# A two-layer diffusion trunk on one core: the context's even layer ahead, the latents' even layer between the context's expert steps

## The chip, the cores and the metric

The kernel runs on one NeuronCore of a Trainium2 chip. The metric is the device time of one execution in microseconds; the median of three runs is shown for the kernel before.

## What is computed

512 tokens of width 1024 in float32: 256 context tokens (tiles 0 and 1 of 128 rows) and 256 latent tokens (tiles 2 and 3). Layer 0 is an even layer (attention), layer 1 a gated DeltaNet; each is followed by PEER, a mixer that fetches experts from tables. adaLN vectors, computed from `c` and `c_ctx`, modulate each part. Cut to what matters:

```python
for l in range(2):
    mx = split(silu(c) @ ada_w[l] + ada_b[l], 6); mc = split(silu(c_ctx) @ ada_w[l] + ada_b[l], 6)
    hx = rms(x) * (1 + mx[1]) + mx[0];            hc = rms(ctx) * (1 + mc[1]) + mc[0]
    if l == 0:  # even: context queries see context keys alone, latent queries see both
        ox = even_out(q(hx), k=cat(k(hc), k(hx)), v=cat(v(hc), v(hx)))
        oc = even_out(q(hc), k(hc), v(hc))
    else:
        ox = deltanet(hx, hc)
    x = x + mx[2] * ox
    x = x + mx[5] * peer(rms(x) * (1 + mx[4]) + mx[3])
    if l == 0:
        ctx = ctx + mc[2] * oc
        ctx = ctx + mc[5] * peer(rms(ctx) * (1 + mc[4]) + mc[3])

def peer(t):  # per token: 8 heads, each picks 16 of 16384 experts
    q = t @ wq; top 16 of q1 @ k1, top 16 of q2 @ k2, top 16 of their 256 sums -> e, gate
    return sum(gate * gelu(u[e] . t) * v[e])
```

The context needs nothing of the latents in layer 0, neither in attention nor in PEER. The latents need the context's keys and values of the even layer, and nothing of the context's PEER.

## The kernel before, in words

Five engine programs and the SP queue run side by side and meet at semaphores; the order on each is the order in which the functions are called at the end of the file. `Pipe` hands PSUM banks from TensorE (PE) to a reader and back, two banks each.

All four tiles go through every stage together:

1. **adaLN of layer 0** (`pe_ada`, L294; `dve_ada`, L312): 12 chunks of 512 columns, each a 2 MB load into one of the two halves of `wbuf`, then eight k-tiles of matmul with two rows of output.
2. **Even layer**: norm and transposes (L368 to L418), input projection (`pe_lin`, L431), latents and heads (`dve_heads`), attention (`pe_attn`, L642 to L660) in 48 units, a unit being one head map of one query tile; the 24 units of the context have 256 keys and those of the latents 512. Behind each fourth unit stands a chunk of adaLN of layer 1, 12 in all. Then the output projection (L431) and the residual.
3. **PEER of layer 0**: norm, query projection (`pe_query`, L798, 16 blocks), then 32 steps, one for each tile and head. A step has 16 slots. In each slot POOL issues two gathers of 128 rows of 4 KB (L828), one from table u for this step and one from table v for the step before; DVE multiplies the u rows with the tokens (L941) and, one piece per slot, does the routing for the step after next (`dve_route`, L850 to L902); ACT builds a diagonal matrix of weights (L973); PE multiplies it with the v rows (L1004, two halves of 512 columns). The rings `uring` and `vring` have eight places each. `vring` is `wbuf`. PE sums a tile in a pair of banks, and there are two pairs.
4. **DeltaNet** (`pe_dn` and its likes), output projection, residual.
5. **PEER of layer 1** for the latents alone: 16 steps.

The SP queue loads 48 weight chunks of 2 MB in the order of use, each as soon as its half of `wbuf` is free. `pe_peer` sets what the PE program holds in the expert stage:

```python
for k_ in range(TOPK):
    if k_ == 1 and n + 2 < steps:
        pe_keyscores(l, n + 2)
    if n:
        ...
        nc.tensor.wait_ge(v_land[m % RING], 16 * (m // RING + 1))
        nc.tensor.wait_ge(diag_done, m + 1)
        for half in range(2):
            last = nc.tensor.matmul(yb[half][:, :], diag[:, m % 4, :], ...)
        last.then_inc(v_read, 1)
```

Of the kernel before, what the change touches and what calls it, by code (L numbers as in the profile page):

```python
# [16 lines left out]
P = 128  # L17
# [16 lines left out]
WCH = 512  # L34
ADA_C = 12
N_PARAM = 6
# [13 lines left out]
_at = 0  # L50
for _n, _w in (("ident", 128), ("ones", 128), ("blk", 128), ("incl", 384), ("strict", 256),
               ("lvl", 2 * 128 * len(LEVELS)), ("iota", 16), ("cosA", 64), ("sinA", 64), ("cosB", 32), ("sinB", 32)):
    CONST[_n] = (_at, _w)
    _at += _w
CONST_W = _at

W_ADA0, W_EVIN, W_ADA1, W_EVOUT, W_WQ0, W_DNIN, W_DNOUT, W_WQ1, W_END = 0, 12, 16, 28, 30, 34, 42, 44, 48
# [38 lines left out]
class Pipe:  # L98
# [6 lines left out]
    def open(self, pe):  # L105
        if self.opened >= 2:
            pe.wait_ge(self.free, self.opened - 1)
        self.opened += 1
        return self.banks[(self.opened - 1) % 2]
# [8 lines left out]
    def take(self, eng):  # L118
        self.read += 1
        eng.wait_ge(self.full, self.read)  # L120
        return self.banks[(self.read - 1) % 2]
# [6 lines left out]
def build(nc, x, ctx_in, cT, ada_b, wstream, small, consts, keysT, w_uq, w_ukv, conv_w, w_ab,  # L128
          peer_u0, peer_v0, peer_u1, peer_v1, out, stop=9):
    with ExitStack() as es:  # L130
# [9 lines left out]
        hT = sb("hT", [P, KD, TOK])  # L140
        htok = sb("htok", [P, NT, D])
        wbuf = sb("wbuf", [P, 2, KD, WCH])
        bc = sb("bc", [P, 4, 2, D])
        cst = sb("cst", [P, CONST_W])
# [9 lines left out]
        SCR = 18432  # L154
        scr = sb("scr", [P, SCR])

        def k(name):
            o, w = CONST[name]
            return cst[:, o:o + w]
# [5 lines left out]
        ident, ones = k("ident"), k("ones")  # L165


        c_ld, p_ld, ctx_ld = sem("consts_landed"), sem("params_landed"), sem("streams_landed")
        ab_ld = [sem(f"ada_bias_landed{i}") for i in range(2)]
        row_ready = Signal(sem("mod_row_ready"))  # L170
        row_st = [sem(f"mod_row_stored{i}") for i in range(2)]
        bc_ld = sem("mod_vectors_landed")
        vec_free = Signal(sem("mod_vectors_free"))
        w_ld = [sem(f"w_landed{i}") for i in range(2)]
# [4 lines left out]
        ps = Pipe(bank[4:6], sem("scores_full"), sem("scores_free"))  # L179
        po = Pipe(bank[6:8], sem("po_full"), sem("po_free"))  # L180
        silu_in, silu_ready = Signal(sem("silu_exp")), Signal(sem("silu_ready"))
# [18 lines left out]
        mark = {}  # L200
        mods = nc.dram_tensor("mods_scratch", (2, 2, 6 * D), F32, kind="Internal").ap()

        xn = scr[:, 4096:8192].rearrange("p (t d) -> p t d", t=NT)
        junk = scr[:, 8192:9216]
# [12 lines left out]
        g = Region(scr)  # L219
        z = g.get(NT * ZW).rearrange("p (t c) -> p t c", t=NT)  # L220
        qkb = g.get(NT * 8 * QK96).rearrange("p (t g c) -> p t g c", t=NT, g=8)
        kvb = g.get(NT * 768).rearrange("p (t c) -> p t c", t=NT)
        bcx = bc[:, 1:3].rearrange("p v s d -> p (v s d)")
        qbT = bcx[:, 0:2048].rearrange("p (h t) -> p h t", h=MH)
        kbT = bcx[:, 2048:4096].rearrange("p (h t) -> p h t", h=MH)
        tmpv = g.get(2048)
        modbuf = scr[:, g.at:g.at + 2048].rearrange("p (s r c) -> p s r c", s=2, r=2)
        mrow, mbias = modbuf[:, 0], modbuf[:, 1]
        wuq_sb = g.get(768).rearrange("p (k c) -> p k c", k=2)
        wukv_sb = g.get(768)  # L230
        cT3 = tmpv[:, 0:3 * TOK].rearrange("p (b t) -> p b t", b=3)
        prob = tmpv[:, 0:1024].rearrange("p (s n) -> p s n", s=2)
# [52 lines left out]
        def pe_ada(l, c):  # L285

            if (l, c) == (0, 0):
                silu_ready.take(nc.tensor)
# [1521 lines left out]

STOP = 9


def _shape_constants():
# [78 lines left out]
```

## Time and profile before

| what | value |
|---|---|
| median of 3 runs | 3517.91 us (3513.59 to 3520.06) |
| the profiled execution | 3516.96 us, span 3514.9 us |
| mean granted TensorE clock | 0.945 |
| PE, DVE, ACT, POOL busy | 78%, 57%, 20%, 47% |
| moved by DMA | 920.68 MB |

The page puts the work in 40 slices of 88 us. In the expert stages (slices 8 to 22 and 33 to 39) the DMA digits are 9 and some 405 GB/s move; everywhere else they are lower. A busy PE in the page is not PE at its peak, since matmuls are pipelined.

### The profile page before, as it was taken

Reading aid. Unit: us, or ns where it says so; the run is one execution under the profiler, and the core shown is the slowest. Engines: PE = TensorE matmul, PEld = TensorE weight load, DVE = VectorE, ACT = ScalarE, POOL = GpSimd, SP = SyncE. Lnnn points to the kernel's source line nnn. Section 1 sums busy time; section 2 is a strip of 40 time slices with the busy share of each in tenths; the row PEclk is TensorE's granted clock in tenths of the full one; section 3 lists DMA queues with packets and bytes.
Section 4 is the critical chain, followed back from the end, with each engine's and each line's share of the span. In section 5 each row is a group of like instructions: output and inputs, shape, how many; then the busy total and the mean of one; then the engine's idle time right before and its main releaser. Section 6 shows DMA issues by size and latency. Waiting matters only on the chain.

```text
span 3514.9 us, 26017 instructions
## 1 busy us (share of the span) xinstructions
PE 2726.1 (78%) x8236; PEld 1257.9 (36%) x8236; DVE 1988.9 (57%) x4559; ACT 699.3 (20%) x1537; POOL 1662.4 (47%) x1680
## 2 busy tenths in 40 slices
PE   7999978677777777777777799766664867777777
PEld 1343434322222222222222364455664532222223
DVE  0154523466666666666665246577784356666653
ACT  0221211122222222222222322111110012222221
POOL 1000001377777777777777300221220057777775
PEclk9999998899999999999999899888986889999999
DMA  7413323499999999999999711000001389999998
GB/s 275 171 72 131 134 82 128 142 408 408 403 408 408 406 407 404 405 406 409 408 403 409 275 72 72 1 1 1 1 1 48 112 299 398 408 406 401 409 406 339
DMA packets 233462, 920.68 MB, mean 262 GB/s; under 512 B 27408, under 2 KB 27536, under 8 KB 227056
## 3 DMA queue, kind: packets, MB, share of 16 engines
q0 software_dynamic: 224448, 811.90, 58.6%
q1 hardware_dynamic: 8880, 107.12, 8.2%
q8 instruction: 69, 1.13, 0.1%
q14 instruction: 65, 0.53, 0.0%
HBM read 917.76 MB, written 1.15 MB: 261 GB/s over the span
## 4 chain that ended last, share of the span: by engine, by line
PE 33%; POOL 29%; DMA 15%; issue 12%; DVE 9%; ACT 2%; SPq 0%; DVEq 0%; POOLq 0%; ACTq 0%
POOL scr L828 15%; POOL wbuf L828 14%; DMA wbuf<-in_peer_v_dram,bc 13%; PE bank L431 6%; PE bank L1004 5%; PE bank L798 5%; PE bank L1135 4%; PE bank L294 4%; DMA wbuf<-in_wstream_dram 2%; DVE wbuf L1556 1%; PE bank L642 1%; PE bank L660 1%; DVE hT L1557 1%; PE bank L1414 1%; DVE hT L1622 1%
## 5 line engine op out<-in xcount | busy, mean ns | idle before, releaser
L1004 PE MATMUL bank<-wbuf,bc 128*128 128x512 f32 x3072 | 1510.9, 617 | 484.3 <-DMA wbuf<-in_peer_v_dram,bc 367.4
L941 DVE SCALAR_TENSOR_TENSOR scr<-scr,htok 128x1024 f32<-128x1024 f32 x768 | 940.6, 1225 | 664.3 <-DMA scr<-in_peer_u_dram,bc 663.8
L1004 PEld LDWEIGHTS bank<-wbuf,bc 128*128 128x128 f32 x3072 | 525.9, 190 | 1436.4 <-DMA wbuf<-in_peer_v_dram,bc 995.8
L828 POOL DMA_INDIRECT scr<-in_peer_u_dram,bc x768 | 774.8, 1009 | 428.1 <-issue 229.3
L828 POOL DMA_INDIRECT wbuf<-in_peer_v_dram,bc x768 | 751.1, 978 | 241.8 <-issue 170.1
L973 ACT ACTIVATE bc<-cst,bc 128x128 f32<-128x128 f32 x768 | 292.9, 399 | 1211.0 <-PE bank L1004 1089.1
L1571 POOL TENSOR_TENSOR hT<-bc,cst 128x512 f32<-128x512 f32 x40 | 54.5, 1367 | 514.0 <-ACT htok L1446 328.1
L294 PE MATMUL bank<-wbuf,cs 128*2 128x512 f32 x384 | 172.6, 603 | 22.0 <-DMA wbuf<-in_wstream_dram 22.0
L338 POOL DMA_DIRECT2D scr<-in_ada_b_dram x24 | 12.6, 527 | 371.3 <-DVE negs L315 233.7
L798 PE MATMUL bank<-hT,wbuf 128*128 128x512 f32 (+1 forms) x512 | 169.9, 495 | 1.4 <-ACT hT L391 1.4
L1135 PE MATMUL bank<-hT,wbuf 128*128 128x512 f32 (+1 forms) x384 | 145.5, 534 | 5.7 <-ACT bc L1180 5.7
L431 PE MATMUL bank<-wbuf,hT 128*128 128x512 f32 (+1 forms) x320 | 135.4, 586 | 1.7 <-ACT hT L380 1.7
L798 PEld LDWEIGHTS bank<-hT,wbuf 128*128 128x128 f32 x512 | 99.1, 194 | 70.7 <-issue 61.6
L356 POOL DMA_DIRECT2D bc<-mods_scratch x12 | 6.5, 548 | 234.2 <-DVE negs L765 140.5
L312 DVE SCALAR_TENSOR_TENSOR scr<-bank,scr 2x512 f32<-2x512 f32 x24 | 16.3, 679 | 170.1 <-PE bank L294 170.1
L850 DVE MAX8 bc<-bank 128x8 f32<-128x128 f32 x96 | 23.6, 288 | 141.8 <-PE bank L785 141.8
L1135 PEld LDWEIGHTS bank<-hT,wbuf 128*128 128x128 f32 x384 | 72.9, 194 | 67.5 <-issue 56.3
L431 PEld LDWEIGHTS bank<-wbuf,hT 128*128 128x128 f32 x320 | 61.9, 194 | 73.8 <-issue 71.7
L431 PE MATMUL bank<-wbuf,htok 128*128 128x512 f32 x192 | 85.9, 610 | 1.4 <-ACT htok L746 1.4
L294 PEld LDWEIGHTS bank<-wbuf,cs 128*2 128x2 f32 x384 | 31.1, 86 | 149.2 <-issue 134.6
L986 ACT ACTIVATE bc<-bc 128x16 f32<-128x16 f32 x48 | 10.4, 216 | 347.0 <-DVE scr L941 347.0
L1446 ACT ACTIVATE bc<-bank 128x512 f32<-128x512 f32 x48 | 28.7, 597 | 247.0 <-PE bank L1332 180.2
(298 smaller groups left out, 2711.4 us busy)
## 6 DMA issues: line engine op xcount, KB each, us to landing
wbuf<-in_wstream_dram SPq DMA_DIRECT2D x48, 2048.0 KB, 8.0
scr<-in_peer_u_dram,bc POOLq DMA_INDIRECT x768, 7.5
wbuf<-in_peer_v_dram,bc POOLq DMA_INDIRECT x768, 7.3
bc<-mods_scratch POOLq DMA_DIRECT2D x12, 512.0 KB, 8.3
cst<-in_consts_dram SPq DMA_DIRECT2D x1, 1384.0 KB, 6.6
R<-in_ctx_in_dram SPq DMA_DIRECT2D x1, 1024.0 KB, 4.8
R<-in_x_dram SPq DMA_DIRECT2D x1, 1024.0 KB, 7.1
out_dram<-R SPq DMA_DIRECT2D x1, 1024.0 KB, 4.0
```

The costliest lines, as they stand in the source:

```text
L294: last = nc.tensor.matmul(b[0:2, :], sc[:, kk, :], wbuf[:, w % 2, kk, :], start=(kk == 0), stop=(kk == KD - 1))
L431: last = nc.tensor.matmul(b[:, 0:n], lhs[:, kk, t * P:(t + 1) * P], wbuf[:, w % 2, kk, 0:n], start=(kk == 0), stop=(kk == KD - 1))
L642: ps.close(nc.tensor.matmul(b[:, 0:nk * P], q, kt, start=True, stop=True))
L660: last = nc.tensor.matmul(b[:, 0:P], probT[:, u % 2, c * P:(c + 1) * P], v, start=(c == 0), stop=(c == nk - 1))
L798: last = nc.tensor.matmul(b[:, 0:n], wbuf[:, w % 2, kk, cb * P:(cb + 1) * P], hT[:, kk, a:a + n], start=(kk == 0), stop=(kk == KD - 1))
L828: nc.gpsimd.indirect_dma_start(ring[:, m % RING, :], None, tab(l, which), bass.IndirectOffsetOnAxis(idx[:, g % 4, k:k + 1], 0)).then_inc(l ...
L941: nc.vector.scalar_tensor_tensor(out=uring[:, m % RING, :], in0=uring[:, m % RING, :], scalar=1.0, in1=htok[:, t, :], op0=ALU.mult, op1=AL ...
L973: nc.scalar.activation(diag[:, m % 4, :], ident, ACT.Copy, scale=w16[:, g % 2, k_:k_ + 1]).then_inc(diag_done, 1)
L1004: last = nc.tensor.matmul(yb[half][:, :], diag[:, m % 4, :], vring[:, m % RING, half * 512:(half + 1) * 512], start=(h == 0 and k_ == 0), ...
L1135: last = nc.tensor.matmul(b[:, a:TOK], wbuf[:, w % 2, kk, cb * P:(cb + 1) * P], hT[:, kk, a:TOK], start=(kk == 0), stop=(kk == KD - 1))
L1414: last = nc.tensor.matmul(b[:, u * P:(u + 1) * P], ktok[:, t, o:o + P], vns[n % 2][:, u, :], start=True, stop=True)
L1571: block_ready.give(nc.gpsimd.tensor_tensor(CTm[:, i], LTm[:, i], lvl[:, li, 0].unsqueeze(1).to_broadcast([P, 4, P]), ALU.mult))
```

## The change

- Weights come in pieces of 256 columns (1 MB): `WCH` 512 to 256, 96 pieces in place of 48 chunks. Three feeds hold them: F with eight places (the space of both rings, before the experts), GF with two (beside the context's experts), H with four (layer 1).
- At the front stand only 8 pieces of adaLN (shift and scale of the first norm), then the even layer **of the context alone** (`pe_even(0, F)`), with pieces 8 to 19 of adaLN of layer 0 behind the input projection and between its 24 attention units; the query projection of the context to the third of eight pieces; then the expert stage starts.
- `weave` runs, in each program of PE, ACT and DVE, a second stream between the expert slots. It holds, in this order: the other five query pieces of the context, adaLN pieces 20 to 23, **the whole even layer of the latents** (`pe_even(1, GF)`), their query projection, and the 24 adaLN pieces of layer 1. Every part of it yields a weight, and at `RATE` 1.35 a weight of w puts the next part w/1.35 slots later. With the weights in the code the latents' norm stands at slots 19 to 23, their input projection at 24 to 58, latents and heads at 60 to 101, attention at 103 to 167, output projection at 177 to 192, query projection at 204 to 249, adaLN of layer 1 at 252 to 323, of 528 slots in all (512 that read v). The latents' first expert step is at slot 256.
- The 24 pieces of adaLN of layer 1 no longer stand in the attention; the four vectors of the latents (512 KB each) are broadcast by SP after the latents' attention; the two side places of GF lie in the space of `prob` and `probT`, so that SP loads the first output pieces only when the attention's last transposes are done.
- Only one pair of banks (6 and 7) sums the experts, one bank (5) takes the key scores and one (4) the values and small jobs of the side stream; `diag` has eight places in place of four. The constants of the DeltaNet are loaded after the expert stage.

```diff
+def weave(main, side, rate):
+    due = 0.0
+    for slot, _ in enumerate(main):
+        while side is not None and due <= slot:
+            w = next(side, None)
+            if w is None:
+                side = None
+            else:
+                due += w / rate
...
+        def pe_beside():
+            for _ in pe_wq(0, 0, F, hTs, range(3, 8)):
+                yield 1
+            yield from pe_ada_side(LATE_GATE, ())
+            yield from pe_even(1, GF)
+            yield from pe_wq(0, 1, GF, hTs, range(8))
+            yield from pe_ada_side(NEXT_LAYER, NEXT_TURNED)
...
         @block.tensor
-            for c in range(ADA_C):
-                pe_ada(0, c)
-            pa.drain(pe)
-            pe_turn(xn, AT, xn_ready)
...
-                pe_query(0)
-                pv.drain(pe)
-                pe_peer(0)
+            for n in range(8):
+                if n >= 2:
+                    pe_ada_turn(n - 2)
+                pe_ada(F, n)
+            pe_ada_turn(6)
+            pe_ada_turn(7)
+            for _ in pe_even(0, F):
+                pass
...
+            for c in range(3):
+                for _ in pe_wq(0, 0, F, hTs, (c,)):
+                    pass
+                if c < 2:
+                    pe_keyscores(0, c)
+            fo[0].drain(pe)
+            weave(pe_peer(0), pe_beside(), RATE)
...
         @block.sync
+            sp.wait_ge(pa.full, mark["o_turned", 1])
+            GF.load(sp, wstream, 12)
+            GF.load(sp, wstream, 13)
+            for v, part in enumerate((2, 3, 4)):
+                vector_load(sp, bcs[1][:, v, :], 0, 1, part, bcs_ld[1])
+            vector_load(sp, gate2x, 0, 1, 5, bcs_ld[1])
```

The PE program inside the expert stage, before: a step is two key score matmuls (L785) and 32 expert matmuls (L1004), in one piece.

```order
L785 MATMUL bank<-keys,scr 128x128 x2
L1004 MATMUL bank<-wbuf,bc 128x512 x32
L785 MATMUL bank<-keys,scr 128x128 x2
L1004 MATMUL bank<-wbuf,bc 128x512 x32
L785 MATMUL bank<-keys,scr 128x128 x2
```

The same program now, at the end of the latents' attention (L765 transposes, L776 scores, L784 values) and at their output projection (L902); L1377 are the expert matmuls, two for a slot, and `big` is the one large buffer that now holds rings and side data.

```order
L1377 MATMUL bank<-big 128x512 x6
L765 MATMUL bank<-fix,big 128x128 x4
L776 MATMUL bank<-big 128x512
L784 MATMUL bank<-big 128x128 x4
L1377 MATMUL bank<-big 128x512 x4
...
L889 MATMUL bank<-fix,big 128x128 x8
L1377 MATMUL bank<-big 128x512 x2
L1180 MATMUL bank<-keys,big 128x128 x2
L1377 MATMUL bank<-big 128x512 x2
L902 MATMUL bank<-big 128x256 x8
L1377 MATMUL bank<-big 128x512 x4
L902 MATMUL bank<-big 128x256 x8
```

Each part of the side stream now stands in PE's queue between the matmuls of two or three expert slots, and whatever it waits for holds the expert matmuls behind it.

The SP queue at the same place: L149 loads a piece of weights, L2258 and L2259 two small matrices, L442 broadcasts a vector from the scratch tensor.

```order
L149 DMA big<-in_wstream_dram 128x2048 x6
L2258 DMA big<-in_w_uq_dram 128x768
L2259 DMA big<-in_w_ukv_dram 128x768
L149 DMA big<-in_wstream_dram 128x2048 x2
L442 DMA big<-mods_scratch 128x1024 x4
L149 DMA big<-in_wstream_dram 128x2048 x11
```

The four broadcasts stand behind the first two output pieces and ahead of the third; before, they were issued by POOL between the stages.

## Rows read from the trace of the kernel before

**Rows 1.** Windows of the stages; columns are in the first row.
```profile
core 0: us, PE busy (x) PEld busy (x) DVE busy (x) ACT busy (x) POOL busy (x), PEclk, DMA share, GB/s
0.00:130.00 130.00, 97.52 (x241) 22.46 (x242) 15.06 (x42) 19.39 (x46) 14.87 (x32) 0.94 0.73 274
130.00:270.00 140.00, 135.20 (x400) 66.39 (x400) 65.72 (x125) 32.89 (x65) 1.04 (x2) 0.99 0.19 70
270.00:456.00 186.00, 171.35 (x708) 76.70 (x707) 91.11 (x276) 30.89 (x88) 11.32 (x22) 0.98 0.38 136
...
661.00:690.00 29.00, 6.12 (x12) 3.11 (x13) 25.85 (x66) 4.31 (x10) 20.63 (x18) 0.53 0.79 262
690.00:1950.00 1260.00, 971.44 (x2066) 346.06 (x2064) 824.47 (x2028) 277.07 (x635) 962.65 (x976) 1.00 1.02 406
...
1994.00:2755.00 761.00, 554.10 (x2912) 404.32 (x2912) 466.43 (x797) 144.72 (x267) 106.02 (x82) 0.83 0.09 32
```

**Rows 2.** The chain that ended last, in order of time: start, us, what.
```profile
15.46 9.32 PE bank L294 x16
...
108.22 7.04 PE bank L294 x16
...
129.70 51.58 PE bank L431 x128
...
462.63 55.22 PE bank L431 x128
...
544.45 36.92 PE bank L798 x80
...
1963.56 29.46 PE bank L1004 x68
...
2794.82 38.00 PE bank L798 x176
```

**Rows 3.** Costliest groups of one expert step, 1000 to 1041.2.
```profile
L1004 PE MATMUL bank<-wbuf,bc 128*128 128x512 f32 x64 | 31.8, 617 | 10.0 <-DMA wbuf<-in_peer_v_dram,bc 8.4 <-ACT bc L973 1.4
L941 DVE SCALAR_TENSOR_TENSOR scr<-scr,htok 128x1024 f32<-128x1024 f32 x16 | 19.7, 1228 | 12.2 <-DMA scr<-in_peer_u_dram,bc 12.1
L828 POOL DMA_INDIRECT scr<-in_peer_u_dram,bc x17 | 17.0, 998 | 5.2 <-issue 5.2
L828 POOL DMA_INDIRECT wbuf<-in_peer_v_dram,bc x17 | 15.9, 937 | 5.2 <-issue 5.2
```

**Rows 4.** Timeline of the latents' attention units; start, us, engine, line.
```profile
419.81 1.02 PE L642 MATMUL bank<-bc 96*128 96x512 f32 x2
...
422.01 1.02 PE L642 MATMUL bank<-bc 96*128 96x512 f32 x2
```

**Rows 5.** Chain again: the adaLN chunks within the attention of the context.
```profile
284.48 6.97 PE bank L294 x16
298.54 6.97 PE bank L294 x16
```

**Rows 6.** Timeline of DVE where it routes and reads the first rows.
```profile
581.85 0.50 DVE L850 MAX8 bc<-bank 128x8 f32<-128x128 f32 x2 [39.87 <-PE bank L785]
...
589.76 0.18 DVE L902 SCALAR_TENSOR_TENSOR bc<-bc 128x16 uint32<-128x16 f32 x1
```

**Rows 7.** The same, when the query projection ends.
```profile
659.23 0.50 DVE L850 MAX8 bc<-bank 128x8 f32<-128x128 f32 x2 [57.79 <-PE bank L785]
659.65 1.21 DVE L941 SCALAR_TENSOR_TENSOR scr<-scr,htok 128x1024 f32<-128x1024 f32 x1
```

**Rows 8.** Waits, 700 to 1800: who waited for whom, total us, times, longest.
```profile
PE bank L1004 <- ACT bc L973: 37.7, 26, 1.7
```

**Rows 9.** DMA issues: operation, count, size, us to landing.
```profile
wbuf<-in_wstream_dram SPq DMA_DIRECT2D x48, 2048.0 KB, 8.0
...
bc<-mods_scratch POOLq DMA_DIRECT2D x12, 512.0 KB, 8.3
...
scr<-in_ada_b_dram POOLq DMA_DIRECT2D x24, 4.0 KB, 5.8
```

More of the change, by code:

```diff
@@ new lines, in pe_ada, with pe_ada_turn, dve_ada @@
+            feed.used[j] = (fo_.full, fo_.closed)
+        def pe_ada_turn(n):
+            fo_ = fo[n >= 20]
+            b = fo_.open(nc.tensor)
+            nc.tensor.wait_ge(row_ready.sem, n + 1)
+            for q in range(2):
+                last = nc.tensor.transpose(b[:, 2 * q:2 * q + 2], mrow[0:2, n % 2, q * P:(q + 1) * P], ident[0:2, 0:2])
+            fo_.close(last)
+        def dve_ada(n):
+            fo_ = fo[n >= 20]
+            l, c = ada_of(n)
+            nc.vector.wait_ge(*landed(n, ab_ld))
+            if n >= 2:
+                nc.vector.wait_ge(*landed(n - 2, row_st))
+            b = fo_.take(nc.vector)
+            if n >= 2:
+                nc.vector.wait_ge(fo_.free, fo_.left)
+            one = 1.0 if c // 4 in (1, 4) else 0.0
+            fo_.release(nc.vector.scalar_tensor_tensor(out=mrow[0:2, n % 2, :], in0=b[0:2, 0:WCH], scalar=one,
+                                                      in1=mbias[0:2, n % 2, :], op0=ALU.add, op1=ALU.add))
+            nc.vector.wait_ge(fo_.free, fo_.left)
+            row_ready.give(nc.vector.tensor_copy(negs[0:2, 6 + n % 2:7 + n % 2], mrow[0:2, n % 2, 0:1]))
@@ new lines, in act_evin @@
+        def act_evin(s, pieces):
+            for c in pieces:
+                for i, t in enumerate(tiles_of(s)):
+                    b = pa.take(nc.scalar)
+                    if c in (4, 5):
+                        dst = vA[:, t, (c - 4) * WCH:(c - 3) * WCH]
+                    elif c < 4:
+                        dst = z[:, i, c * WCH:(c + 1) * WCH]
+                    else:
+                        dst = z[:, i, LAT + (c - 6) * WCH:LAT + (256 if c == 6 else 416)]
+                    pa.release(nc.scalar.activation(dst, b[:, 0:dst.shape[1]], ACT.Copy))
+                    yield 3
+                mark["z", s, c] = pa.left
@@ new lines, in pe_subln @@
+        def pe_subln(s):
+            yield 2
+            yield 2
+            yield 2
+            for i in range(2):
+                o_ready.take(nc.tensor)
+                for half in range(2):
+                    b = pa.open(nc.tensor)
+                    for q in range(4):
+                        kk = half * 4 + q
+                        last = nc.tensor.transpose(b[:, q * P:(q + 1) * P], z[:, i, kk * P:(kk + 1) * P], ident)
+                    pa.close(last)
+                yield 2
+            mark["o_turned", s] = pa.closed
@@ L420, in pe_turn, with pe_lin @@
             pa.drain(nc.tensor)
[L423 to L427 removed]
+        def pe_lin(first, pieces, lhs, tiles, pipe):
+            for c in range(pieces):
+                j, w = H.get(nc.tensor, first + c)
                 for t in tiles:
@@ L1870 @@
     aw = np.asarray(ada_w)
+    shapes = _shape_constants()
     arrays = {
```

1479 lines of the change are left out of this document (915 added, 564 removed).

## The prediction

> **What bounds the kernel now.** I read the windows by stage first [rows 1]. Two kinds of stage show. In the expert stage of layer 0 (690 to 1950) the DMA share is 1.02 at 406 GB/s, while PE is busy 77% and DVE 65% of the time: the gathers set the pace. Everywhere ahead of it (0 to 660) the DMA share is 0.19 to 0.73 and PE is nearly full, in 130 to 270 for 135.2 of 140 us. So some 660 us of mostly PE work stand in front of a stage that PE could have shared. The chain of waits says the same [rows 2]: ahead of 660 it consists of PE blocks, and in the expert stage (in between, not shown) it goes through gathers.
>
> One step of 16 slots [rows 3] takes 41.2 us, a slot 2.57: 1.05 MB at 407 GB/s. When PE is not held up it needs 29.46 us for 68 records of L1004 [rows 2], 0.433 each, four to a slot: 1.73 us. So PE has 0.84 us to spare in a slot. DVE is busy 824.47 us in 1260 [rows 1], 1.68 a slot, and has 0.89 to spare.
>
> **The change part by part.** The sum is made against the profiled execution, 3516.96 us, 1 us below the median of 3517.91; from here on one of 0.2% (7 us) counts as a difference, which is about what a measurement of this kernel can tell from none.
>
> *The front.* My mark is DVE's third product with expert rows, now at 659.65 [rows 7]: before it DVE had waited 57.79 us for the key scores that stand behind the whole query projection, and from it on the stage flows. The changed front, step by step, each from the start of the program:
>
> - adaLN, 8 pieces: a 512-column chunk takes 7.04, a piece half, 3.5, and 0.4 for its row and transposes; the first chunk took 9.32, so 2.3 more once. PE began at 15.46 behind a load of 2 MB and the large constants [rows 2]; 1 MB alone lies between 4 and 8 us (2 MB landed in 8.0 [rows 9]), I take a start at 8. End at 41.
> - First norm: 115.3 to 129.7 for four tiles [rows 2], for two 8 us. 49.
> - Input projection: 128 records in 55.22 us is 0.43 for 512 columns [rows 2], 0.215 for 256. Sixteen products of 16 records, one piece narrower: 52. PE was busy 135.2 us in 130 to 270 [rows 1], about 107 of it projection; the rest, 28, has latents, heads and the first scores of four tiles, so 11 for two. adaLN pieces 8 and 9: 7. DVE's normalising is now covered by less projection: 10, my choice between 0 and 20. 129.
> - Context attention: 14.06 us from one adaLN chunk to the next [rows 5], less 6.97 leaves 1.77 a unit. Now a piece for three units: 8.8, ten times, less the thin ends: 81. 210.
> - Sub-norm and transposes 9, output projection half of 55.22, 28. 247.
> - Second norm: 26.6 us from the end of the output projection (517.9) to 544.45 [rows 2], about 8 of them the vectors (landed in 8.3 [rows 9]), which now land earlier; half of the rest and a little: 11. 258.
> - First query piece, two blocks of 3.6 (38.00 us for 176 records [rows 2]), and key scores: 9. Two routings of 8.1 (581.85 to 589.94 [rows 6]) and three reads: 21. **288.**
>
> So the front gives **-371 us**. Its bounds: 275 if DVE's work is hidden, 310 if small stores and loads delay the adaLN rows.
>
> *Slots 0 to 15.* Before, 12 records of L1004 ran by 690 [rows 1], so slot 16 began near 684, 24 us behind the mark. Now PE ends the third query piece at 280 and still has ten blocks (36) and four adaLN pieces (14): slot 16 at 330, 42 behind the mark. **+18.**
>
> *Slots 16 to 251, 235 of them with the latents' even layer.* Bare, 235 x 2.57 = 604. By bytes: 20 pieces of 1.05 MB, 2.1 MB of vectors and 0.8 MB, 24 MB at 0.407 MB/us: 59, so 663. By PE: 235 x 1.73 and key scores, 415; beside them input projection 52, latents and heads 11, 24 attention units at the 2.2 us between L642 at 419.81 and 422.01 [rows 4], 53, output projection 28, query 57, norm transposes 10: 626. The limits take turns, though, so I take the larger one in each stretch: 8 slots of norm 21 (bytes); input projection, 34 slots, 34 x 1.73 + 52 = 111 (PE); latents and heads, 42 slots, 108 by bytes, about 118 where DVE does 30 us of heads in 21 slots; attention, 65 slots, 168 (PE and bytes alike); output, 26 slots, 77; second norm and query, 55 slots, 161 (bytes). Sum 656. To it come two waits. The side stream has some 84 parts in PE's queue, and each can wait for ACT or DVE while expert matmuls stand behind it. The trace has one such wait: PE for ACT's diagonal, 37.7 us in 26 times [rows 8], 1.45 each. I let a third of the 84 wait so long: 40. And at the output projection PE, DVE and SP meet: the first two pieces and four vectors, 4.2 MB, are only asked for when the last transpose is done, and DVE reads the first result with the vector that lands last; beside the gathers that is between 10 and 20 us, with three slots of cover: 15. Together 711: **+107.**
>
> *Slots 252 to 323, adaLN of layer 1.* Bare 72 x 2.57 = 185; 24 pieces, 25 MB: 61. PE would need 72 x 1.73 + 24 x 3.5 = 209. Bytes bound: **+61.** Before, they stood in the attention as 12 chunks of 7 us, with DMA at 0.38 [rows 1]; that time of PE is gone from the front and lies in the 81 above.
>
> *One pair of sum banks.* At a tile change PE waits until DVE has read the sums; 0 to 4 us each, four times in both layers, behind rings of eight: **+6.**
>
> Nothing for the rest: the DeltaNet's matmuls keep their shapes but for products of 256 columns at half the time; its constants (1.2 MB) and weights are asked for where 2 MB were before; in layer 1 the gathers wait for later query pieces, but DVE still waits for the end of the query. Bounds -5 and +8.
>
> Sum: -371 + 18 + 107 + 61 + 6 = -179. **Forecast 3338 us.**
>
> POOL's row bears on a price that I have left out. While DVE was 89% busy (661 to 690) a gather's issue took 20.63/18 = 1.15 us, and 962.65/976 = 0.99 in the steady stage [rows 1]. The Trainium skill, in GPSIMD Engine Reference, Specifications, says that GpSimd shares its SBUF interfaces with VectorE and contends with instructions of two SBUF inputs or in a 2-port mode. By that rule the heads' 21 slots, where DVE is densest, would go at 2.9 us a slot, 61 us in all; my 118 has 66 for them, so that sum would not move, but any stretch in which DVE is dense and PE waits would be dearer.
>
> **The rivals.**
>
> *Side bytes are cheap (3296).* POOL's loop, two issues of 0.97 on average and two gaps of 0.31 [rows 3], is 2.55 us, the slot within 1%. Were POOL the limit and not the engines behind it, added bytes would ride along until PE bounds: slots 252 to 323 cost 24 in place of 61, and 16 to 251 some 5 less: 3338 - 42. For it: the gaps are constant and no gather waits for a read. Against it: a DMA share of 1.02. The Trainium skill's page DMA: Bandwidth & Descriptors, Bandwidth, puts the fabric's ceiling at 435 GB/s, above the 407 here. By it 100 MB in slots 252 to 323 would take 231 in place of 246 us, an estimate of 15 less.
>
> *Coupling (3420).* Every one of the 84 parts costs 1.45 us: 122 in place of 40. For it: banks 4 and 5 are single, so a value product waits for DVE's piece of the same slot; the attention's loop PE, DVE, ACT closes within two parts. Against it: parts are 2.2 or 3 slots apart (5.7 to 7.7 us), and DVE and ACT can run up to eight slots ahead.
>
> *Convoy (3550, the other side).* The same queue, but each part holds PE 3 us: the expert matmuls behind it are late, `v_read` is late, POOL stops at a full ring and then gathers neither u nor v, and DVE and ACT starve in turn. 84 x 3 - 40 = 212 more. It decides from (179 + 40)/84 = 2.6 us a part. For it: small loads of adaLN rows took 5.8 us to land [rows 9], as long as two slots; a piece of weights has about 10 us to land in the adaLN part. Against it: rings of eight hold 20 us of work.
>
> *No shorter front:* that the context's even layer takes nearly as long as all four tiles, being latency bound. PE's 135.2 of 140 us speaks against it; I give it no case of its own beyond the bound of 310.
>
> **How the numbers follow.** Forecast 0.47; cheap bytes 0.19; coupling 0.25; convoy 0.07; something else that leaves no difference 0.02. Faster by over 0.2%: 0.91; within: 0.02; slower: 0.07. The forecast's own bounds (front -13 and +22, waits 0 to 55 for the 55 I took and as much again) reach 3290 to 3400; with most of cheap bytes and of coupling, 3275 to 3440. Left out are the convoy and the ends.
>
> **What would show it.** The third product with expert rows near 288 us. Slot 16 of PE near 330. From there to the last query block of the latents about 711 us, with PE busy over 85% and DMA share near 0.93; then about 246 us of adaLN at share 1.0; then slots of 2.57 again. The last expert matmul of layer 0 near 1813 in place of 1993, and from there to the end 1522 us as before. It is wrong in its first step if the mark comes after 310; in its second if the window of the side stream is over 770 us, and PE's waits for ACT or DVE then show by how much; cheap bytes would show as more than 420 GB/s in the adaLN part.

## The result, and the profile after

| | before | after |
|---|---|---|
| median | 3518.98 us (3513.59 to 3526.26) | **3363.7 us** (3359.82 to 3373.7) |
| ratio, 95% interval | | **0.9547** (0.9519 to 0.9575) |
| the profiled execution | 3516.96 us | 3373.70 us, span 3371.9 |
| moved by DMA | 920.68 MB | 942.62 MB |

The prediction was 3338 us, in a range of 3275 to 3440. The profiled execution is the slowest of the four after the change, 10 us over their median, and the steps below are compared with it. Part of the 10 us shows beside the traces of the experiments: in the five whose kernels are the same up to there (e5, e6, e8, e11, e12) the latents' query projection begins at 927.4 to 933.0 us, here at 934.7. So an event near 930 us is known to some 7 us, one ahead of 630 us to about 2.

The stages of the changed kernel as windows; columns as in [rows 1].

```profile
core 0: us, PE busy (x) PEld busy (x) DVE busy (x) ACT busy (x) POOL busy (x), PEclk, DMA share, GB/s
0.00:130.00 130.00, 107.80 (x489) 71.61 (x490) 30.47 (x70) 26.53 (x63) 9.65 (x22) 0.95 0.64 243
130.00:270.00 140.00, 121.11 (x560) 78.95 (x558) 48.35 (x161) 35.05 (x95) 12.92 (x25) 0.90 0.37 132
344.00:628.00 284.00, 233.40 (x705) 126.07 (x704) 180.46 (x441) 66.73 (x171) 197.80 (x169) 0.96 0.94 346
628.00:804.00 176.00, 169.93 (x592) 87.09 (x591) 132.55 (x362) 63.72 (x157) 139.89 (x119) 0.99 0.96 356
804.00:934.00 130.00, 106.20 (x332) 60.44 (x331) 82.66 (x199) 25.42 (x59) 90.72 (x81) 0.96 1.00 390
934.00:1090.00 156.00, 142.37 (x459) 84.70 (x459) 83.29 (x211) 32.00 (x83) 112.03 (x103) 1.00 1.00 389
1090.00:1320.00 230.00, 220.69 (x699) 84.29 (x698) 127.44 (x343) 40.44 (x98) 163.12 (x143) 0.99 1.02 412
1320.00:1837.00 517.00, 405.58 (x864) 146.81 (x861) 310.43 (x746) 102.85 (x251) 376.20 (x380) 1.00 1.00 395
1837.00:2707.00 870.00, 627.41 (x3324) 494.62 (x3324) 515.90 (x953) 161.28 (x306) 132.16 (x105) 0.82 0.14 49
```

The DMA share is 0.94 or more from 344 to 1837 us, where [rows 1] had 0.19 to 0.73 up to 660 us, and PE, busy 77% in the bare expert stage of before, is now busy 97% in the latents' attention (628 to 804) and 96% beside adaLN of layer 1 (1090 to 1320). The window from 344 to 628 (norm, input projection, latents and heads) is full in neither: PE 82%, DMA 346 GB/s.

The front and the start of the experts, PE's timeline (start, us, engine, line; L970 query projection, L1180 key scores, L388 adaLN, L1377 expert matmuls; in brackets the idle time before, and what ended it):

```profile
255.60 1.97 PE L461 MATMUL bank<-fix,big 128*128 128x128 f32 x8 [6.72 <-DVE big L955]
...
260.76 8.76 PE L970 MATMUL bank<-big 128*128 128x256 f32 x32 [0.73 <-ACT big L941]
...
289.06 0.61 PE L1180 MATMUL bank<-keys,big 128*128 128x128 f32 x4
289.51 31.25 PE L970 MATMUL bank<-big 128*128 128x256 f32 x144
320.68 3.62 PE L388 MATMUL bank<-big,cs 128*2 128x256 f32 x16
325.09 3.61 PE L388 MATMUL bank<-big,cs 128*2 128x256 f32 x16 [0.79 <-DVE big L411]
...
339.05 5.32 PE L388 MATMUL bank<-big,cs 128*2 128x256 f32 x16 [5.97 <-DMA big<-in_wstream_dram]
344.31 1.98 PE L1377 MATMUL bank<-big 128*128 128x512 f32 x4
```

DVE's first product with expert rows, from its own timeline:

```profile
286.91 1.22 DVE L1309 SCALAR_TENSOR_TENSOR big<-big 128x1024 f32<-128x1024 f32 x1
```

A product takes 1.14 us with its successor on its heels, so the third, the prediction's mark, starts at 289.2 us; it stood at 659.65 [rows 7]. What PE waited for between 344 and 1330 us (total us, times, longest; "issue" is idle time with no releaser in the profile):

```profile
PE bank L1377 <- ACT big L1343: 66.8, 56, 10.6
PE bank L1377 <- DMA big<-in_peer_v_dram,big: 19.8, 25, 2.0
PE bank L902 <- DVE big L919: 7.3, 1, 7.3
PE bank L1377 <- DVE big L1293: 6.2, 2, 3.7
PE bank L902 <- issue: 3.5, 1, 3.5
```

The wait for ACT's diagonals is the large one: 66.8 us in 56 times, against 37.7 us in 26 in 1100 us of the stage before [rows 8]. How it arises shows in the input projection of the latents, on both engines (L515 a product of the projection, L532 ACT's copy of it, L1343 the diagonals):

```profile
370.11 3.62 PE L515 MATMUL bank<-big 128*128 128x256 f32 x16
...
373.76 0.38 ACT L532 ACTIVATE big<-bank 128x256 f32<-128x256 f32 x1 [5.59 <-PE bank L515]
...
374.04 0.68 ACT L1343 ACTIVATE big<-fix,big 128x128 f32<-128x128 f32 x2
...
374.58 3.67 PE L1377 MATMUL bank<-big 128*128 128x512 f32 x8 [0.86 <-ACT big L1343]
...
378.09 3.62 PE L515 MATMUL bank<-big 128*128 128x256 f32 x16
```

ACT's program is woven like PE's. So the copy of a product stands ahead of the next slot's diagonal. ACT has idled 5.59 us waiting for PE to finish the product; then PE waits 0.86 us for ACT's copy and the diagonal behind it. `diag` has eight places, but ACT can't use them to run ahead: its queue is held by a copy whose input is made by the engine that waits for what is behind the copy. That happens at each of the 16 products between 370 and 508 us and at each of the 16 between 934 and 1090, with one shorter wait beside them in either stretch. Together these waits are some 27 of the 66.8 us. The two longest, 10.65 and 7.94 us, stand in the heads:

```profile
559.13 3.75 PE L1377 MATMUL bank<-big 128*128 128x512 f32 x4 [10.65 <-ACT big L1343]
```

After either of them the next four records took 3.75 us, where four took 1.98 at 344.31. The granted clock from 540 to 570 us is 0.77.

### The profile page after: what moved, and what is told of

Read it like the earlier page. It is cut to its first block, busy times and chain, and to the rows that moved or that the text cites. A ratio compares the mean times of both kernels' runs of the same rounds, so it can differ in the third digit from the quotient of the medians.

```text
span 3371.9 us, 28914 instructions
## 1 busy us (share of the span) xinstructions
PE 2709.5 (80%) x9388; PEld 1468.9 (44%) x9388; DVE 1954.4 (58%) x4583; ACT 703.0 (21%) x1643; POOL 1763.6 (52%) x1667
## 2 busy tenths in 40 slices
DMA packets 243667, 942.62 MB, mean 280 GB/s; under 512 B 28416, under 2 KB 28864, under 8 KB 228544
## 4 chain that ended last, share of the span: by engine, by line
PE 45%; DMA 18%; POOL 15%; DVE 11%; issue 8%; ACT 3%; SPq 0%; DVEq 0%; ACTq 0%; POOLq 0%
POOL big L1197 15%; PE bank L1377 15%; DMA big<-in_peer_v_dram,big 15%; PE bank L970 5%; PE bank L1511 4%; PE bank L388 3%; PE bank L515 3%; DMA big<-in_peer_u_dram,big 2%; PE bank L1126 2%; PE bank L902 2%; DVE big L1935 1%; PE bank L776 1%; DMA big<-mods_scratch 1%; DVE big L1995 1%; PE bank L1793 1%
## 5 line engine op out<-in xcount | busy, mean ns | idle before, releaser
L1377 PE MATMUL bank<-big 128*128 128x512 f32 x3072 | 1479.9, 615 | 377.5 <-DMA big<-in_peer_v_dram,big 259.9
L1309 DVE SCALAR_TENSOR_TENSOR big<-big 128x1024 f32<-128x1024 f32 x768 | 937.5, 1222 | 605.6 <-DMA big<-in_peer_u_dram,big 603.5
L1377 PEld LDWEIGHTS bank<-big 128*128 128x128 f32 x3072 | 541.4, 191 | 1223.7 <-DMA big<-in_peer_v_dram,big 646.1
L1197 POOL DMA_INDIRECT big<-in_peer_u_dram,big x768 | 811.7, 1057 | 384.9 <-issue 231.1
L1197 POOL DMA_INDIRECT big<-in_peer_v_dram,big x768 | 822.9, 1071 | 335.5 <-PE bank L1377 182.7
L1343 ACT ACTIVATE big<-fix,big 128x128 f32<-128x128 f32 x768 | 268.4, 394 | 594.8 <-PE bank L1377 502.1
L388 PE MATMUL bank<-big,cs 128*2 128x256 f32 x768 | 179.4, 388 | 18.2 <-DMA big<-in_wstream_dram 13.2
L970 PE MATMUL bank<-big 128*128 128x256 f32 x768 | 173.6, 385 | 1.7 <-ACT big L1086 1.0
L970 PEld LDWEIGHTS bank<-big 128*128 128x128 f32 x768 | 148.2, 194 | 29.9 <-issue 10.1
L1511 PE MATMUL bank<-big 128*128 128x512 f32 (+1 forms) x384 | 145.6, 534 | 6.2 <-ACT big L1558 6.2
L388 PEld LDWEIGHTS bank<-big,cs 128*2 128x2 f32 x768 | 62.9, 86 | 135.1 <-issue 42.2
L515 PE MATMUL bank<-big 128*128 128x256 f32 (+1 forms) x512 | 110.1, 373 | 1.7 <-ACT big L487 1.7
L515 PEld LDWEIGHTS bank<-big 128*128 128x128 f32 x512 | 95.0, 192 | 21.4 <-issue 10.2
L429 POOL DMA_DIRECT2D big<-in_ada_b_dram x20 | 10.6, 529 | 178.3 <-DVE negs L414 177.5
L1511 PEld LDWEIGHTS bank<-big 128*128 128x128 f32 x384 | 73.0, 195 | 68.0 <-issue 59.3
L442 POOL DMA_DIRECT2D big<-mods_scratch x7 | 3.9, 558 | 161.5 <-DVE negs L1159 141.5
L902 PE MATMUL bank<-big 128*128 128x256 f32 x256 | 61.1, 399 | 11.5 <-DVE big L919 7.3
```

What stands on the lines that cost most here:

```text
L388: last = nc.tensor.matmul(b[0:2, 0:WCH], sc[:, kk, :], w[:, kk, :], start=(kk == 0), stop=(kk == KD - 1))
L515: last = nc.tensor.matmul(b[:, 0:n], hTs[:, kk, i * P:(i + 1) * P], w[:, kk, 0:n], start=(kk == 0), stop=(kk == KD - 1))
L902: last = nc.tensor.matmul(b[:, 0:WCH], oTs[s][:, kk, i * P:(i + 1) * P], w[:, kk, :], start=(kk == 0), stop=(kk == KD - 1))
L970: last = nc.tensor.matmul(b[:, 0:256], w[:, kk, cb * P:(cb + 1) * P], hT_[:, kk, :], start=(kk == 0), stop=(kk == KD - 1))
L1197: nc.gpsimd.indirect_dma_start(ring[:, m % RING, :], None, tab(l, which), bass.IndirectOffsetOnAxis(idx[:, g % 4, k:k + 1], 0)).then_inc(l ...
L1309: nc.vector.scalar_tensor_tensor(out=uring[:, m % RING, :], in0=uring[:, m % RING, :], scalar=1.0, in1=hts[t // 2 if l == 0 else 0][:, t % ...
```

## The experiments

Ratios are to the kernel before, each measured beside it; the change itself has 0.9547. Beside the ratio I give two kinds of events of the trace, the last expert matmul of layer 0 (1836.9 us after the change) and the borders of the stretches. Where nothing differs yet between two kernels, these agree within 2 us up to the latents' attention and within 7 us at the query projection behind it.

**e1_act_late.** ACT's side stream one slot later.

```diff
-def weave(main, side, rate):
-    due = 0.0
+def weave(main, side, rate, due=0.0):
...
-            weave(act_peer(0), act_beside(), RATE)
+            weave(act_peer(0), act_beside(), RATE, 1.0)
```

> ACT's side stream starts one slot later than PE's, nothing else. Theory (lockstep): after each product of 16 records of the side stream PE waits 0.86 us, 17 times in 370 to 508 us (13.8 us) and 17 times in 934 to 1090 us (13.5 us), because ACT's copy of that product stands ahead of the next diagonal in ACT's program. With the copy one slot later the diagonal is there already: those waits go, and the time falls by 14 us (input projection alone, DMA share 0.90 there) to 27 us (both): 3337 to 3350 us against 3363.7. Rival (bytes): the gathers set the pace and PE's waits are only where its slack shows: the waits go, the time stays within 5 us of 3363.7.

Ratio **0.9475** (0.9446 to 0.9504), last expert matmul of layer 0 at 1804.5 us, 32 earlier. PE's timeline of the same stretch (lines stand one lower):

```profile
364.77 3.69 PE L514 MATMUL bank<-big 128*128 128x256 f32 x16 [0.89 <-ACT big L486]
368.30 3.60 PE L1376 MATMUL bank<-big 128*128 128x512 f32 x8
371.73 3.62 PE L514 MATMUL bank<-big 128*128 128x256 f32 x16
```

And PE's waits from 344 to 1330 us:

```profile
PE bank L1376 <- DMA big<-in_peer_v_dram,big: 38.8, 48, 3.1
PE bank L1376 <- ACT big L1342: 26.2, 8, 11.2
```

Expert matmuls now follow the product without a gap; waits for ACT fall by 40 us, those for gathers rise by 19. A product and two slots take 6.96 us (364.77 to 371.73) where they took 7.98 (370.11 to 378.09). So a wait that shows as 0.86 us cost 1.02. The input projection ends at 477.0 in place of 499.1 us, and from 370 to 500 us DMA moves 399 GB/s at a share of 1.01 in place of 330 at 0.90.

The query projection takes 138.0 us from first to last record in place of 150.8, but adaLN of layer 1, where bytes bind, takes 10 us more. The two together, with the gap between them, take 381.7 us in place of 386.0. So the input projection and the heads gave nearly all of the gain, and in the stretch that already had a DMA share of 1.00 most of it was taken back.

The theory holds. By the ratios the gain is 25 us, at the upper end of the 14 to 27 expected. The 32 of the trace are measured against the slowest execution of the change.

**e2_heads_wide.** `HEADS_B, HEADS_A = (3, 3, 4, 4), (3, 3, 4, 4, 4)` becomes `(5, 5, 6, 6), (5, 5, 6, 6, 6)`, and so do the yields of DVE.

> The nine parts of the latents' heads get weights of 5 and 6 in place of 3 and 4: 14 slots more for the same DVE work; query projection and adaLN move 14 slots later. Theory (DVE in bursts): PE's two long waits for diagonals, 10.65 us at 559 and 7.94 us at 604, stem from DVE, busy 86% in 500 to 600 us; they go or halve, the time falls by 9 to 18 us: 3345 to 3355 us. Rival (PE work is conserved): the waits go, but the same work stands in fewer slots later, where PE and bytes are full, so the time changes by less than 5 us.

Ratio 0.9556 (0.9523 to 0.9588), last expert matmul at 1837.8: **nothing gained**. The longest wait for ACT falls from 10.6 to 5.3 us, the sum from 66.8 to 53.0, and waits for gathers rise from 19.8 to 39.0. The attention starts 34 us later for 13.5 slots more, a full 2.5 us each. The rival holds in its outcome: the waits moved from ACT to the gathers and the time stayed.

**e3_vectors_early.** The four vectors lie where the attention's values were, so they can be asked for when the last value product is done.

```diff
-            sp.wait_ge(pa.full, mark["o_turned", 1])
-            GF.load(sp, wstream, 12)
-            GF.load(sp, wstream, 13)
+            sp.wait_ge(fo[1].full, mark["valued", 1, NU - 1])
             for v, part in enumerate((2, 3, 4)):
                 vector_load(sp, bcs[1][:, v, :], 0, 1, part, bcs_ld[1])
             vector_load(sp, gate2x, 0, 1, 5, bcs_ld[1])
+            sp.wait_ge(pa.full, mark["o_turned", 1])
+            GF.load(sp, wstream, 12)
+            GF.load(sp, wstream, 13)
```

> The four vectors of the latents are asked for when the last value product is done, ahead of the first two output pieces, in place of behind them. Theory (the late vector holds PE at the output projection): PE's wait of 7.28 us for DVE at 860 us goes; the time falls by 6 to 10 us: 3354 to 3358 us. Rival (another wait takes its place): the pieces land later behind nothing new but the gathers, or the bytes only move: within 3 us of 3363.7.

Ratio 0.9521 (0.9492 to 0.9549), last expert matmul at 1828.0, 9 us earlier. PE's timeline there:

```profile
845.02 3.69 PE L902 MATMUL bank<-big 128*128 128x256 f32 x16 [2.98 <-issue]
848.55 3.60 PE L1377 MATMUL bank<-big 128*128 128x512 f32 x8
851.98 3.62 PE L902 MATMUL bank<-big 128*128 128x256 f32 x16
```

The wait of 7.3 us is gone, and the output projection takes 53.6 us in place of 63.3. That much of the theory holds in the trace. Of the rival something holds too: from the last score of the attention to the first output record it is 72.5 us here, where the change and the five kernels that are the same up to there take 65.1 to 70.1. The query projection begins at 926.1 us, against 927.4 to 934.7 in those six, so what the edit gives lies between 1 and 9 us. The intervals of the two ratios overlap, and the gain is not shown in the whole time.

**e8_query_wide.** The latents' query blocks yield 8 in place of 4, on all three engines.

> The 16 query blocks of the latents get a weight of 8 in place of 4: slots 204 to 298 in place of 204 to 251, and adaLN of layer 1 stands 47 slots later. Theory (bytes bind there, DMA share 1.00 at 389 GB/s in 930 to 1090 us): nothing to gain, within 5 us of 3363.7. Rival (PE and its 13.5 us of waits bind there): PE has slack in the wider stretch, the time falls by 10 to 15 us.

Ratio 0.9535 (0.9504 to 0.9565). Query projection, adaLN and the bare slots up to the same slot take 503 us; after the change they take 386 and 47 slots of 2.57 more, 507. That is no difference, as the theory said; of the 13 us by which the last expert matmul comes earlier, 7 are there before the query projection starts.

**e4_not_woven.** `RATE = 1e9`: the first part of the side stream behind the first slot, all the rest behind the second.

> RATE is set so high that the whole side stream runs behind the first expert slot, before all other slots: the order of the work is that of the change, without the overlap. Theory (the gain is overlap): the context's front took 247 us from the end of adaLN to the mark, some 45 of it adaLN pieces and 43 query and routing, so an even layer of two tiles is 159 us, with 512 keys some 185; to it come 13 query pieces at 7.2 (94) and 28 adaLN pieces at 3.9 (109): 389 us in the open. The expert stage is then bare: 24 + 512 x 2.57 = 1340. Its last matmul comes at 289 + 389 + 1340 = 2018 us in place of 1837, the whole at 3530 to 3560 us. Rival (the gain lies in the smaller pieces, the eight places of weights and the deeper diagonals, not in the overlap): under 3450 us.

3636.75 us, ratio **1.0348** (1.0301 to 1.0395), slower than the kernel before. The side stream by itself, as windows:

```profile
290.00:400.00 110.00, 100.95 (x475) 80.77 (x474) 3.88 (x12) 18.73 (x48) 3.76 (x4) 0.98 0.36 126
400.00:500.00 100.00, 66.90 (x269) 40.86 (x268) 52.83 (x119) 32.97 (x75) 0.00 (x0) 0.69 0.03 8
500.00:600.00 100.00, 73.92 (x338) 58.58 (x337) 28.20 (x72) 20.18 (x41) 0.00 (x0) 0.85 0.25 90
```

And what PE waited for between 400 and 540 us (L718 and L726 turn the heads, L641 is DVE's rotation):

```profile
PE bank L718 <- DVE big L641: 10.7, 1, 10.7
PE bank L726 <- DVE big L641: 9.3, 2, 5.9
```

It ends at 754.6 us, 466 behind the mark where I had worked out 389. Of the 77, some 65 lie in the even layer with its norms (338.0 to 587.9 us, 250 where I had 185) and 17 in the 28 adaLN pieces (126 where I had 109, with PE waiting for DVE's rows); the query pieces were 4 shorter. From the end of the input projection to the first score it is 48 us, of which PE waits 24 for DVE and 7 for ACT. Those waits bring a second cost: between 406 and 473 us the granted clock is 0.55 (1.00 is 2.4 GHz, the lower of the two levels 1.2), and the transposes of heads take 1.94 us for eight records, where the woven kernel has 1.04 at 592.68 us. PE was busy 37.9 us in that stretch; an estimate from these two durations is that 17 us of it would not be there at the full clock. From the first expert matmul that reads v (781.1) to the last (2107.4) it is 1326 us, as bare as expected, and the rest of the program takes 1531. So the overlap is worth 273 us, and the order without it loses some 120 against the kernel before. Why it loses them was not taken apart; the kernel before takes four tiles at a time through its even layer, and its clock from 130 to 456 us is 0.98 to 0.99 [rows 1].

**e5_ada_less_pe, e6_ada_less_bytes, e12_less_both.** adaLN of layer 1 with an eighth of PE's work, with an eighth of the bytes, and with both.

```diff
+            ks = range(KD) if n < 24 else (0,)
-            for kk in range(KD):
+            for kk in ks:
...
+        m = 256 if 44 <= self.order[j] < 68 else 2048
-        sp.dma_start(self.slots[j % n].rearrange("p k c -> p (k c)"), wstream[self.order[j]])
+        sp.dma_start(self.slots[j % n].rearrange("p k c -> p (k c)")[:, 0:m], wstream[self.order[j]][:, 0:m])
```

> The 24 adaLN pieces of layer 1 multiply one k-tile of eight (seven eighths of that projection are left out; the vectors are other numbers); all loads stay. Theory (bytes bind in slots 252 to 323, as predicted): PE loses 24 x 3.4 = 82 us of work, the time stays within 5 us of 3363.7. Rival (PE binds, 220.7 us busy of 230): the stretch falls toward the bare 185 us plus what bytes ask for, 20 us or more less.

> Of the 24 adaLN pieces of layer 1 only an eighth of each is loaded (the rest of the place holds what was there; the vectors are other numbers): 22 MB less; all of PE's work stays. Theory (both limits alike, PE 221 and bytes some 230 us): 5 to 15 us less. Rival 1 (bytes alone bind, and PE would need the 209 us of the prediction): 22 to 37 us less. Rival 2 (PE alone binds): within 3 us.

> The 24 adaLN pieces of layer 1 with one k-tile of eight and an eighth of each load (seven eighths of that projection are left out): neither PE's work nor the bytes are there, the parts and their waits are. Theory (PE and bytes are limits of about the same height in slots 252 to 323, which is why taking either alone gave nothing): the 72 slots fall from 230 us to about 190, the whole by 35 to 45. Rival (neither was the limit, POOL's loop or the parts' waits were): within 10 us.

Ratios 0.9583 (0.9566 to 0.96), 0.9533 (0.9506 to 0.956) and **0.9466** (0.9438 to 0.9495); by the medians e12 is 33 us below the change, by the ratios 29, both a little less than the 35 to 45 expected. The profiled executions of e5 and e12 are each the fastest of their kernel, 14 us under the median, so whole times are compared by the ratios and the traces only stretch by stretch. The window from 1095 to 1270 us, columns as in [rows 1], first of the change itself:

```profile
1095.00:1270.00 175.00, 168.89 (x528) 65.19 (x527) 101.00 (x277) 32.51 (x79) 128.56 (x111) 0.98 1.02 412
```

Of e5, without seven eighths of PE's work:

```profile
1095.00:1270.00 175.00, 126.89 (x275) 45.46 (x275) 98.63 (x271) 28.53 (x69) 117.47 (x110) 0.91 1.02 412
```

Of e6, without seven eighths of the bytes:

```profile
1095.00:1270.00 175.00, 173.62 (x557) 68.82 (x556) 110.85 (x307) 34.48 (x84) 133.06 (x116) 1.00 0.98 365
```

Of e12, without both:

```profile
1095.00:1270.00 175.00, 143.00 (x342) 51.14 (x341) 121.80 (x327) 36.47 (x89) 136.61 (x127) 0.99 1.01 392
```

Without PE's work DMA still moves 412 GB/s and POOL issues as many gathers (110 for 111): bytes bind. Without the bytes PE is busy 99% and 5 gathers more are issued: PE binds. Without both the stretch speeds up clearly: 127 gathers, 16 more, near the bare stage's pace of 154 in 200 us (1400 to 1600), which would be 135. From the first query record of the latents to the last expert matmul of layer 0 it is 902.2 us after the change, 902.6, 900.8 and 857.8 in the three. From the first to the last adaLN record it is 229.0 us, and 226.8, 215.3 and 182.8 in the three. Two limits lie within some 15 us of each other, and removing either alone gives no more than that in the stretch and nothing in the whole time.

e6 has a remainder. Its adaLN stretch ended 14 us sooner (215.3 in place of 229.0), but the bare stretch behind it took 528.5 in place of 516.2 us; from 1500 to 1700 us it moved 380 GB/s at a share of 0.99, an issue of POOL took 155.78/146 = 1.07 us, and the kernel before, the change and those of e1 to e5, e7 and e8 have 0.98 to 1.00 there. e12 has the same edit of the loads, and there the bare stretch takes 518.1 us and an issue 0.98. So the edit by itself does not bring it about; whether it was chance stays open.

**e7_rate_17.** `RATE = 1.7`.

> RATE 1.7 in place of 1.35: the side stream ends near slot 257 and is denser by a quarter. Theory (PE's work is the limit in most of the woven part): 62 slots more are bare, where PE idles 0.82 us in each: 51 us more, 3405 to 3425 us. Rival 1 (cost is a wait for each part, their number is the same): within 10 us. Rival 2 (convoy: denser parts make the rings run empty): over 70 us more.

Ratio **0.9689** (0.967 to 0.9709), median 3411.92: 48 us more, last expert matmul 37 us later. From 370 to 990 us PE is busy 88% at a DMA share of 0.92; up to 1190 us it waits 73.3 us in 59 times for diagonals, against 66.8 in 56 after the change, so the waits are hardly more. The cost is that PE's slack of the bare slots goes unused, 0.6 us for each of 62 slots. No convoy.

**e11_extra_bytes.** 24 loads of 1 MB that nobody reads, in the bare stretch.

```diff
+            for m in range(24):
+                sp.wait_ge(v_read, 328 + 8 * m)
+                if m >= 2:
+                    sp.wait_ge(more_ld[m % 2], 16 * (m // 2))
+                sp.dma_start(side_slots[m % 2].rearrange("p k c -> p (k c)"), wstream[m]).then_inc(more_ld[m % 2], 16)
```

> The change with 24 loads of 1 MB more, one every 8 slots from slot 328 on, into the two places of the side stream, read by nobody: 25.2 MB more in a stretch that has no side work, nothing else. Theory (bytes bind in the bare expert stage): 25.2 MB at 0.407 MB/us is 62 us; the stretch from slot 324 to the end of layer 0 grows from 516 to 578 us and the whole by 55 to 65. Rival (POOL's loop of two issues and two gaps binds, 2.57 us a slot, and added bytes ride along): under 15 us more.

Ratio **0.972** (0.9686 to 0.9754), median 3418.41: 55 us more. From the last adaLN record to the last expert matmul it is 568.8 us in place of 516.2. The window that was 395 GB/s with 380 gathers issued:

```profile
1320.00:1837.00 517.00, 379.31 (x761) 138.43 (x760) 298.40 (x716) 96.55 (x233) 370.20 (x363) 0.94 1.03 410
```

Added bytes don't ride along: 25.2 MB cost 52.6 us, 0.85 of their price at 407 GB/s; the window moved 410 GB/s in place of 395. Bytes bind the bare stage, not POOL's loop.

**e9_late_early and e10_and_rate.** e1 and e3 together; then with `RATE = 1.26`.

> ACT's side stream one slot later and the four vectors asked for early, together. In the trace the last expert matmul of layer 0 came 32 us earlier by the first and 9 us earlier by the second. Theory (they stand in different stretches and add): last expert matmul near 1796 us, ratio to the kernel before 0.943 to 0.948. Rival (the bytes take back the second, since with ACT later the stretch from 846 to 1090 us is at a DMA share of 1.02 already): near 1804 us, the ratio that the first had alone.

> The two edits and RATE 1.26 in place of 1.35: the side stream ends 21 slots later, the query projection of the latents starts near slot 219 of the 225 by which it must. Theory (PE's work limits the attention): RATE 1.7 cost 37 us for 62 slots, 0.6 each, so 21 slots more give 12 us: last expert matmul near 1784, ratio 0.940 to 0.945. Rival (bytes limit nearly everywhere by now): within 4 us of the two edits alone.

e9: 3329.9 us, ratio **0.9456** (0.9431 to 0.9481), last expert matmul at 1798.5. e10: 3323.59 us, ratio **0.9439** (0.9412 to 0.9467), last expert matmul at 1787.2. Both beat the change as well as the kernel before. e3's edit adds 6 of its 9 us to e1's. RATE 1.26 adds 11 in the trace, as worked out, but all of it stands at slot 16 already (332.7 in place of 345.0 us, as one adaLN piece less is ahead of it), so PE's limit in the attention is not what this shows; and the medians of e9 and e10 can't be told apart.

## Why the prediction was right, and what it mis-sized

The direction and the mechanism hold: the overlap makes the time, PE and bytes take turns as limits, and the front is as short as forecast. The time is 26 us over the forecast, and within the range. Part of the nearness is luck, as terms that were 63 us too small stand against others 27 too large. Against the profiled execution's span of 3371.9 us:

| stretch | predicted | trace | |
|---|---|---|---|
| start to mark | 288 | 289.2 | +1 |
| to slot 16 | 42 | 55.1 | +13 |
| slots 16 to 251 | 711 | 747.4 | +36 |
| slots 252 to 323 | 246 | 229.0 | -17 |
| slots 324 to the last expert matmul | 526 | 516.2 | -10 |
| to the end | 1522 | 1535.0 | +13 |

- **The front** (-371 predicted, -370.5 found). adaLN ended at 43.7 (41), the first score stood at 133.9 (129), the output projection ended at 248.9 (247), the query projection began at 260.8 (258). The step held nearly everywhere because it was made of PE's blocks, and PE stayed the bound. Yet e4 shows how far that method carries: for the latents' layer in the open it missed 77 us, since there DVE's heads with rotation are not covered.
- **Slot 16**: +13 was lost. The third query piece was 6 us late (key scores and their waits), and the fourth adaLN piece waited 5.97 us for its load, which had only two places and stood beside gathers; I had costed no load there.
- **Slots 16 to 251: the step that was mis-sized.** Two errors stand in it. First, the slots of the six stretches, 8, 34, 42, 65, 26 and 55, add up to 230 and not 235. Five slots at 2.57 are 13 us. It shows in the prediction itself: the larger limit of each stretch can't sum to 656 us when the bytes alone ask for 663. Second, the coupling of the parts. 40 us was taken for ACT and DVE over 84 parts; up to 1090 us PE waits 65.8 us for ACT's diagonals, in 55 times. PE's busy time from 344 to 1090 us is 651.9 where I had 626, and a share of that is the same cost: a run of matmuls that is followed by a wait shows some 0.16 us longer (1.02 less 0.86). In e1, with those waits mostly gone, the stretch takes 705.3 us in place of 747.4, of which PE is busy 645.8. The forecast's argument that ACT "can run up to eight slots ahead" was wrong: the order of ACT's queue holds it. That is shown for the products of the input and query projections. The two long waits in the heads, 18.6 us, are another matter, with DVE busy 86% from 500 to 600 us. The rival *coupling* asked for 122 us at every part; most parts of the attention cost none.
- **The 15 us at the output projection** were 7.3 for DVE's vector and 3.5 for the first piece, 10.8. Behind the wait of 7.3 us, 16 records took 5.85 us in place of 3.69. e3 removed the 7.3, of which 1 to 9 us came through.
- **Bytes in slots 252 to 323**: 44 us over bare slots and not 61. PE needed 220.7 us of 230 where I had 209, and DMA moved 412 GB/s in place of 407. e5, e6 and e12 show both limits at work. That this time agrees with the 231 us that the prediction drew from a ceiling of 435 GB/s is an accident. The Trainium skill, in DMA: Bandwidth & Descriptors, Bandwidth, puts the fabric's ceiling there; in the fourteen traces here no slice of the pages passes 413 (they are 83 to 91 us long). At 412 GB/s the 230 us moved 94.8 MB, where 72 slots and 24 pieces are 100.7: two pieces and up to eight slots of gathers lie on the other side of a border of the stretch.
- **Side bytes cheap** (0.19): refuted by e11, 52.6 us for 25.2 MB.
- **Convoy** (0.07): did not come, not even at RATE 1.7.
- **One pair of sum banks** (+6): PE's waits for DVE's residual (L1293) come in four tile changes, 2.4, 3.7 and 4.3 us in layer 0 and 4.3 in layer 1, 14.8 in all. The term was too small by 9 us as a wait; how much of it the gathers took back was not measured.
- **The end** (+13): in the other twelve kernels, whose code there is the same, it takes 1526 to 1540 us, against 1522 in the one trace of before. Part of it is spread; a few us may belong to the constants of the DeltaNet, now loaded after the experts. That wasn't tried alone.
- **POOL and DVE.** An issue of a gather took 163.12/143 = 1.14 us beside adaLN, with DVE 55% busy, and 376.20/380 = 0.99 in the bare stage with DVE 60% busy. So DVE's busy share alone does not order that pair; with seven eighths of PE's adaLN work away (e5) the first is 117.47/110 = 1.07. In heads, with DVE at 86% (500 to 600 us), it is 79.9/65 = 1.23. The rule that I had weighed is that of the Trainium skill (GPSIMD Engine Reference, Specifications), contention with DVE instructions that have two SBUF inputs or run in a 2-port mode. The heads would agree with it, the other pair gives it no support, and no run here counts such instructions apart.

## What to carry to other kernels

When a second stream is woven into a steady one, it is not enough that each engine keeps the same order: an engine that empties PSUM for the side stream must do so behind what the main stream needs next from it. Shift that engine's side stream by one slot; here that gave 25 us by the ratios. And before removing one of two limits of a stretch, look at both shares: with PE at 96% and DMA at 1.02, taking away either alone left the whole time where it was. When a forecast takes the larger limit stretch by stretch, add up the slots and hold the sum against each limit by itself; here that would have found 13 us.

In a steady stage with slack on PE, the value of side work is the slack that it fills, so it should be spread over as many slots as its due time allows (RATE 1.7 lost 48 us). Overlap also pays for work that would be slow in the open: 466 us of side stream cost 208 when woven (1837 less the mark, 289, and 1340 of bare slots).

## What the runs showed of the hardware

A DMA share of 1.00 is not yet full here: in the latents' query projection (934 to 1086 us) the share is 1.00 at 389 GB/s, and with PE's waits removed the same work (907 to 1045 us of e1) has 1.02 at 408. A gather's time from issue to landing is a sign as well: 6.9 us over the program, 16.2 from 835 to 860 us, beside the vectors and the first output pieces. The broadcast of a 512 KB vector took 16.9 us to land behind two pieces of weights and 10.9 ahead of them.

Matmuls that alternate in short runs are not slower for it. A run's length in the timeline overlaps the start of the next one (364.77 and 3.69 long, but the next starts at 368.30), so the distance between starts is the measure: in e1 it is 3.43 us for 8 records of 512 columns, 0.429 each, against 29.46 for 68 [rows 2], 0.433 each.

PE's clock falls with its waits and makes them dearer. Behind waits of 10.65, 7.94 and 7.28 us the next run took 1.6 to 1.9 times as long as elsewhere, and behind the waits of 0.86 us, as at 374.58, it did not.
